# Front half of a hybrid DeltaNet and S5 block on eight cores: loads in one queue, order of U, decay product, y's rows by DMA

**Profile.** One profiled execution on the slowest core, in us unless ns is written; L12 is line 12 of the kernel. 1 busy time (PEld: TensorE's weight loads), 2 busy tenths in 40 slices (PEclk: granted clock), 3 DMA queues, 4 the chain that ended last, 5 costly groups with the idle time before them and its releaser, 6 DMA issues. The chain is left out here.

```text
span 710.5 us, 9913 instructions; the slowest of 8 cores (699.5 to 710.5 us)
## 1 busy us (share of the span) xinstructions
PE 632.6 (89%) x3482; PEld 476.5 (67%) x3482; DVE 479.6 (68%) x1303; ACT 262.4 (37%) x644; POOL 167.3 (24%) x130
## 2 busy tenths in 40 slices
PE   2849699599898899999999999999999999999974
PEld 2433599586485377877877887878778877575531
DVE  2689899847302225688888878888888788875132
ACT  3535410132031244644355345453563444322110
POOL 1023394473000113402213124032221211101000
PEclk9977688678886899999999999999999999999998
DMA  8846100013205383501203105021030030447573
GB/s 270 260 154 199 43 1 0 1 18 51 89 3 177 104 231 129 147 32 56 93 2 99 51 1 129 21 79 71 1 90 1 7 112 3 154 166 228 197 204 122
DMA packets 22787, 67.41 MB, mean 95 GB/s; under 512 B 7361, under 2 KB 7697, under 8 KB 21714
## 3 DMA queue, kind: packets, MB, share of 16 engines
q1 hardware_dynamic: 21216, 63.05, 29.2%
q10 hardware_dynamic: 1522, 3.72, 1.7%
HBM read 65.03 MB, written 0.56 MB: 92 GB/s over the span
## 5 line engine op out<-in xcount | busy, mean ns | idle before, releaser
L170 PE MATMUL ps<-hH,wH 128*128 128x512 f32 (+1 forms) x320 | 132.0, 412 | 1.6 <-PEq L1015 1.4
L172 PE MATMUL ps<-hH,wL 128*128 128x512 f32 (+1 forms) x320 | 118.5, 370 | 0.0
L171 PE MATMUL ps<-hL,wH 128*128 128x512 f32 (+1 forms) x320 | 118.1, 369 | 0.0
L165 POOL TENSOR_TENSOR wL<-raw,wH 128x1024 fp32r<-128x1024 f32 x27 | 65.5, 2429 | 176.3 <-ACT wH L160 176.3
L170 PEld LDWEIGHTS ps<-hH,wH 128*128 128x128 f32 x320 | 60.8, 190 | 10.9 <-issue 4.9
L172 PEld LDWEIGHTS ps<-hH,wL 128*128 128x128 f32 x320 | 60.3, 189 | 10.8
L1580 ACT ACTIVATE xs<-ps,cols 128x128 f32<-128x128 f32 x56 | 20.6, 367 | 118.1 <-PE ps L1433 118.0
L171 PEld LDWEIGHTS ps<-hL,wH 128*128 128x128 f32 x320 | 60.9, 190 | 4.3
L1758 DVE SCALAR_TENSOR_TENSOR kc<-cin_k,cw,kc 128x1024 f32<-128x1024 f32 x24 | 30.8, 1282 | 13.0 <-ACT kc L1513 12.4
L1706 POOL TENSOR_TENSOR dec<-dec,cst 128x128 f32<-128x128 f32 x8 | 3.6, 455 | 141.4 <-ACT dec L1558 141.4
L638 PE MATMUL ps<-wada,p 128*128 128x512 f32 x64 | 34.1, 691 | 2.2 <-DMA wada<-in_wada_dram 2.1
(11 more groups left out here) (410 smaller groups left out, 1399.0 us busy)
## 6 DMA issues: line engine op xcount, KB each, us to landing
raw<-in_w_dram SPq DMA_DIRECT2D x63, 512.0 KB, 4.6
wada<-in_wada_dram SPq DMA_DIRECT2D x8, 1024.0 KB, 6.6
rg<-g_scratch SPq DMA_DIRECT2D x8, 512.0 KB, 7.2
gtan<-in_wgate_dram SPq DMA_DIRECT2D x8, 512.0 KB, 4.2
xr<-in_x_dram ACTq DMA_DIRECT2D x5, 512.0 KB, 8.5
kc<-in_w_dram SPq DMA_DIRECT2D x4, 512.0 KB, 8.5
xr<-in_x_dram SPq DMA_DIRECT2D x3, 512.0 KB, 6.7
Y<-in_w_dram SPq DMA_DIRECT2D x2, 512.0 KB, 9.5
```

Of the source, the lines that this page charges most:

```text
L165: ins = eng.tensor_tensor(lo, raw_of(t), hi.bitcast(F32), ALU.subtract)
L170: pe.matmul(dst, lh, rh, start=first, stop=False)
L171: pe.matmul(dst, lh, rl, start=False, stop=False)
L172: return pe.matmul(dst, ll, rh, start=False, stop=last)
```

**Timings so far.**

| what | us |
|---|---|
| median of three executions | 705.61 (704.2 to 707.49) |
| the profiled execution | 712.58 |
| its span on the slowest core (core 4) | 710.5 |
| spans of the eight cores | 699.5 to 710.5 |
| TensorE busy | 632.6 (89%) |
| VectorE busy | 479.6 (68%) |
| ScalarE busy | 262.4 (37%) |
| GpSimd busy | 167.3 (24%) |

**Task.**

```python
mod = c @ w_ada + b_ada                      # shift, scale, gate
h = rmsnorm(x) * (1 + scale) + shift
proj = h @ w_in                              # qkv, z_a, beta_in, a_in, u_s5, z_b, gates
y_a = deltanet_branch(qkv, z_a, beta_in, a_in, ...)   # decay g, beta from a_in, beta_in
y = s5_scan(u_s5, ...)                       # states of 32 groups, then y = C x + D u
gy = gelu(y)
y_b = (gy * sigmoid(gy @ glu_w + glu_b) * silu(z_b)) @ w_proj_b
merged = sigmoid(gate_a) * y_a + sigmoid(gate_b) * y_b
out = rmsnorm(x + gate * (merged @ w_out)) * final_norm_w
```

**Patch.** All loads of x go through the queue of the modulation weights, each into a place of its own; the weights get six places in place of two. The S5 inputs b, c and d come behind. VectorE takes the table doubling and the fourth weight in another order, and folds the 1 of the scale into the bias. ScalarE alone copies U's banks, each as soon as its last product is done; VectorE copied four of eight. The decay and beta weights' high and low parts stand side by side, so that one product with hH gives both (32 rows), and VectorE adds them. The product with JSWAP stands between the first and the second group of y's taps. y's rows are moved by DMA within SBUF; before, TensorE gathered them with a selection matrix. Three of four tiles of the z_b product go to the first block's end.

```diff
-RX, RA = 3, 2
+RX, RA = 4, 4
...
+        def z_rows(pe, n):
+            t = TILES_ZB[n]
+            wait_landed(pe, t)
+            for kk in range(2):
+                k = 2 * n + kk
+                mm = pe.matmul(ps[:, 0, :], hO[:, k, :], raw_of(t)[:, kk * CW:(kk + 1) * CW], start=(k == 0), stop=(k == KT - 1))
+            mm.then_inc(w_used, 1)
...
@@ sync, first block @@
+                    def load_ada(u):
+
+                        m, half = ADA[u // 2]
+                        r = u % 2
+                        if u >= RA:
+                            sp.wait_ge(ada_in[u % RA], 16)
+                        if u >= 6:
+                            sp.wait_ge(ada_used, u - 3)
+                        sp.dma_start(ada_piece[u], a["wada"][2 * m + half][:, r * KT // 2:(r + 1) * KT // 2, :]).then_inc(ada_in[u % RA], 16)
                     for n in range(2):
+                        load_x(n)
                     sp.dma_start(cst[:, :, :], a["cst"]).then_inc(k_in, 16)
-                    sp.dma_start(xr[:, 2, :], a["x"][2]).then_inc(x_in[2], 16)
-                    for dst, n in ((s5p, "s5p"), (s5b, "s5b"), (s5c, "s5c"), (s5d, "s5d")):
-                        ap = dst[tuple([slice(None)] * len(a[n].shape))]
-                        sp.dma_start(ap, a[n]).then_inc(s5_in, 16)
-                    for f in range(2):
-                        load_ada(f)
+                    load_x(2)
+                    sp.dma_start(s5p[:, :, :], a["s5p"]).then_inc(small_in, 16)
+                    load_x(3)
+                    for n in range(4, NT):
+                        load_ada(n - 4)
+                        load_x(n)
                     sp.dma_start(mask[:, :], a["mask"]).then_inc(mask_in, 16)
-                    for f in range(2, 4):
-                        load_ada(f)
-                    for t in range(RW):
-                        load_w(sp, t)
+                    load_w(sp, 0)
+                    load_ada(4)
+                    load_ada(5)
+                    sp.dma_start(s5b[:, :, :, :], a["s5b"]).then_inc(s5_in, 16)
+                    load_ada(6)
+                    load_ada(7)
+                    load_w(sp, 1)
+                    load_w(sp, 2)
...
+                    for i in range(CT):
+                        sp.wait_ge(yo_done, 2 * i + 2)
+                        sp.dma_start(y4[:, i * P:(i + 1) * P],
+                                     yo[i % NY].rearrange("c j g i -> c j (g i)")).then_inc(y_moved[i % NY], 16)
@@ scalar, first block @@
-                        if n + RX < NT:
-                            act.dma_start(xr[:, n % RX, :], a["x"][n + RX]).then_inc(x_in[n % RX], 16)
...
-                    act.wait_ge(w_used, TILE_ZB)
-                    for jr in range(0, STEP, 2):
+                    for jr in range(STEP):
+                        if jr < STEP - 1:
+                            act.wait_ge(u_full, jr + 1)
+                        else:
+                            act.wait_ge(w_used, TILE_ZB)
                         act.activation(un[:, :, jr, :], ps[:, jr, :].rearrange("p (g i) -> p g i", i=GI), ACT.Copy).then_inc(un_done, 1)
@@ gpsimd, first block @@
-                    s5_params_pool(pool, bscr)
                     split_lo(pool, 0)
+                    pool.wait_ge(par, PAR_FACTOR)
+                    pool.wait_ge(s5_in, 16)
+                    for part in range(3):
+                        s5_params_pool(pool, bscr, part)
                     split_lo(pool, 1)
-                    for k in HL_POOL:
-                        h_lo(pool, k)
-
+                    h_lo(pool, HL_POOL[0])
                     split_lo(pool, 2)
+                    h_lo(pool, HL_POOL[1])
+
                     split_lo(pool, 3)
@@ tensor, first block @@
-                    for n in range(3):
+                    for n in range(NT):
+                        if n == 4:
+                            pe.wait_ge(ada_out, 1)
+                        if n >= 4:
+                            modulation(n - 4)
                         transpose_x(n)
...
+                    for u in range(4, 2 * len(ADA)):
+                        modulation(u)
+                    pe.wait_ge(ada_out, len(ADA) + 1)
+                    for k in range(KT):
+                        wait_h(k)
+                        for jr in range(STEP):
+                            mm = u_part(k, jr)
+                            if k == KT - 1:
+                                mm.then_inc(u_full if jr < STEP - 1 else w_used, 1)
+                        if k % 2 and k < KT - 1:
+                            mm.then_inc(w_used, 1)
...
-                                mm = product3(pe, ps[0:2 * HEADS, 6 + n, :], baH[:, k, :], baL[:, k, :], hH[:, k, n * HALF:(n + 1) * HALF],
-                                              hL[:, k, n * HALF:(n + 1) * HALF], k == 0, k == KT - 1)
+                                cols_, rows2, rows1 = slice(n * HALF, (n + 1) * HALF), ps[0:4 * HEADS, 6 + n, :], ps[0:2 * HEADS, 6 + n, :]
+                                if k < KT - 1:
+                                    pe.matmul(rows2, baP[:, k, :], hH[:, k, cols_], start=(k == 0), stop=False)
+                                mm = pe.matmul(rows1, baH[:, k, :], hL[:, k, cols_], start=False, stop=False)
+                                if k == KT - 1:
+                                    mm = pe.matmul(rows2, baP[:, k, :], hH[:, k, cols_], start=False, stop=True)
...
-                    for i in range(NY):
-                        y_taps(i)
+                    y_taps(0)
+                    pe.wait_ge(ba_copied, 1)
+                    for n in range(NT):
+                        tr = pe.transpose(ps[:, 2, n * 4 * HEADS:(n + 1) * 4 * HEADS], baT[:, n * P:(n + 1) * P], cst[0:4 * HEADS, IDENT, 0:4 * HEADS])
+                    tr.then_inc(ba_t, 1)
                     pe.wait_ge(state, 9)
                     pe.matmul(ps[:, 3, :], cst[:, JSWAP, :], flat(t2), start=True, stop=True).then_inc(J_full, 1)
+                    y_taps(1)
                     pe.wait_ge(state, 10)
-                    def y_rows(i):
...
-                        pe.wait_ge(yo_done, 2 * i + 2)
-                        for j in range(STEP):
-                            mm = pe.matmul(ps[:, YB, i * P:(i + 1) * P], sel[:, STEP - 1 - j:STEP - 1 - j + P], yo[i % NY][:, j, :, :].rearrange("c g i -> c (g i)"),
-                                           start=(j == 0), stop=(j == STEP - 1))
-                        mm.then_inc(y_turned, 1)
...
-                    y_rows(CT - 1)
+                    pe.wait_ge(own_ready, 1)
+                    for n in range(3):
+                        z_rows(pe, n)
@@ vector, first block @@
-                    dve.wait_ge(mod_done, 2 * f + 1 + f // 2)
-                    dve.tensor_tensor(modT[:, c0:c0 + 4], modT[:, c0:c0 + 4], bada[:, c0:c0 + 4], ALU.add).then_inc(mod_done, 1)
+                        dve.wait_ge(mod_done, 2 * f + 1)
+                        dve.scalar_tensor_tensor(modT[:, c0:c0 + 4], modT[:, c0:c0 + 4], 1.0 if m == SCALE else 0.0, bada[:, c0:c0 + 4],
+                                                 ALU.add, ALU.add).then_inc(mod_done, 1)
...
                     column_block(1)
-                    one_plus_scale(0, 5)
-                    normalise(7)
-                    table_double(ct, st_, 4)
...
                     h_lo(dve, KT // 2 - 1)
+                    table_double(ct, st_, 4)
                     column_block(2)
...
+                    wait_lo(dve, TILE_U + 2)
                     table_start(ct2, st2)
...
-                    dve.wait_ge(w_used, TILE_ZB)
-                    for jr in range(1, STEP, 2):
-                        dve.tensor_copy(un[:, :, jr, :], ps[:, jr, :].rearrange("p (g i) -> p g i", i=GI)).then_inc(un_done, 1)
@@ scalar, second block @@
+                    for n in range(NY):
+                        act.wait_ge(y_moved[n], 16 * CT // NY)
+                    act.activation(th4[:, :], y4[:, :], ACT.Square).then_inc(gelu_act, 1)
                     act.dma_start(cG[:, :], a["cT"]).then_inc(gate_in, 16)
-                    act.wait_ge(gate_zero, 1)
-                    act.dma_start(gateB[0:1, :], a["bgate"]).then_inc(gate_in, 16)
-                    act.activation(th4[:, :], yp, ACT.Square).then_inc(gelu_act, 1)
```

More of the change, by code:

```diff
@@ L105, in build_program @@
         cst = sb("cst", [P, NCONST, P])
+        raw_at = nc.sbuf_base
         raw = sb("raw", [P, RW, D])
+        hO = sb("hO", [P, KT, OWN])
+        own_ready = sem("own_ready")
+        y_at = nc.sbuf_base
         wH = sb("wH", [P, RS, D], F32R)
+        y4 = nc.alloc_sbuf_tensor_at("y4", [P, S5W], F32, offset=y_at)
         wL = sb("wL", [P, RS, D], F32R)
@@ L192, in build_program, with s5_step_size @@
         PAR_ANGLE, PAR_FACTOR, PAR_DONE = 11, 30, 68
-        def s5_step_size(act):
-            act.wait_ge(s5_in, 64)
+        def s5_step_size(act, small_in):
+            act.wait_ge(small_in, 48)
```

(138 more changed lines are left out.)

73 lines of the change are left out of this document (31 added, 42 removed).

**Predicted.** The prediction took VectorE's serial list, not TensorE, to limit the first 250 us of a 710.5 us span. Gains of 7 + 6 + 15 = 28 us, less 2, gave 705.6 - 26 = 679.6: 680 us, range 671 to 693.

**Outcome.** The edit saved 1.5% of the run time.

The changed kernel took 696.27 us in the median, the kernel before it 706.55 us in the same series: a ratio of 0.9852, interval 0.9819 to 0.9885. It is faster by 10.3 us, or 1.5%, and the time lies outside the range forecast. A change of less than 2% counts as the same here, a case to which the forecast gave 0.03. Both medians are over four executions; ratios, and all medians from here on, leave out disturbed executions.

The account below looks back on a forecast made before the run.

Parts of the forecast that it names:

- The front: Up to U's start: x arrives without gaps through one queue, VectorE reaches the last modulation block about 7 us earlier.
- Collision with GpSimd: VectorE's front: table doubling and GpSimd's S5 factors still collide, one reason no more than about 7 us is gained.
- U's copies by ScalarE alone: Ahead of U's transposes: copying bank by bank during the last k cuts TensorE's 7.81 us wait below 1, about 6 gained.
- Sixteen decay products fewer and J (the product with JSWAP) placed earlier: Decay stage: 16 of 48 products at 0.26 us go, 4.2 us; J ahead of second taps hides a wait; 6 together.
- y's rows by DMA: Up to gelu's transposes: selection products leave TensorE, z products no longer stand ahead; 15 us earlier, decay's 6 included.
- the z products fill the wait for the moved rows: After the last eviction: moving rows by DMA costs some 3 us, an estimate, which z products fill.
- Given back for colder TensorE stretches and a later weight: Deduction from the 28 us gain: 2 us for colder TensorE stretches and a later weight landing.
- The forecast's sum: Whole kernel: 7 + 6 + 15 = 28 us, 2 given back, so 26 us off 705.6.
- The forecast's counter-story: Front: x behind weights starves VectorE, S5 inputs stall tables 20 us, row moves wait 10: 707 us; same 0.03, slower 0.02.

**Why the prediction missed: the front lost 4 us where 7 were to be gained.**

The main cause of the outcome: the change gains about 12 us on cores with one clock (spans 701.2 to 689.4 us in the mean), because U's copies by ScalarE save 6.4 us (with the copies shared again the transposes of the S5 weights start at 152.5 us in place of 146.1) and the stretch from these transposes to gelu's is 12.4 us shorter (70.7 to 58.4 us); the reordered front costs 4 us at the start of U = h W_u, and the second block gives 3 us back, nearly all of it because some of its products run at half clock.

- **The front, forecast 7 us earlier: this is the step that failed.** The forecast said that one queue with free places lets x arrive without gaps, and that VectorE then gets to the last modulation block sooner. U started 3.8 us later on cores with the same clock, and 6.9 us later on the cores profiled as slowest. VectorE had hardly been waiting for x: of 18.5 us of its waits in the front, 3.1 had to do with a tile of x, 8.1 stood ahead of its first operation and 5.3 were eight round trips to GpSimd, which the change left as they were. The change made the first wait longer, 13.1 us for the S5 parameters, which one semaphore then counted together with c and the bias. Taking them off that wait moved U from 84.2 to 81.5 us in the mean over the cores; putting the whole front back in the old order moved it to 80.1, where it had been (79.9). The seven us of gain were in none of these kernels.
- **Collision with GpSimd.** The forecast kept it as a reason for not gaining more, and rightly. It is not the reason for the loss: with GpSimd's S5 factors moved away from VectorE's shifted rows of h, U started at 83.6 us in place of 84.2, as the collision then fell on the table steps.
- **U's copies by ScalarE alone, forecast 6 us.** Right in size: 6.4 us. The forecast read it as the end of a wait of 7.81 us. That wait moved: TensorE now waits 8.80 us for VectorE behind U's transposes in place of ahead of them. What is saved is four copies by VectorE and the transposes, which no longer stand behind the end of VectorE's list. Added to the front this made 13 us by the forecast and 2.3 us in the traces, all of the difference being the front's.
- **Sixteen decay products fewer and J (the product with JSWAP) placed earlier, forecast 6 us; with y's rows by DMA, 15 us.** Both terms were too large. From the transposes of the S5 weights to the products of the scan's states that go into y, 4.2 us were gained, where sixteen products at a spacing of 0.23 us make 3.7. To gelu's transposes it is 12.4 us. With y's rows back on TensorE these came 5.9 us later than in the changed kernel. Another 3 us have to do with hO, the own rows of h: VectorE now adds them up in the first block, so that TensorE no longer waits 2.62 us for them in the second. The forecast's rows came from a core whose clock was 0.81, while four others had 1.00: at 1.00 the decay products stood 0.23 us apart and not 0.26. It also said that the z products fill the wait for the moved rows. They did, but the second block begins only when they end, 2.1 us after the rows have landed, and TensorE then stands 3.88 us for gelu.
- **Given back for colder TensorE stretches and a later weight, forecast 2 us.** Between gelu's transposes and the heads' start 3.2 us are lost. On the slowest cores the GLU product waits 2.5 to 3.6 us for its weight, but in the mean of the four cores that had the full clock in both kernels it starts only 0.3 us later behind gelu's transposes than before (2.4 and 2.2 us). The rest is clock: GLU's eight products ran at a granted clock of 0.50 at first and took 5.1 to 5.5 us in place of 3.60, which is 1.8 us, and the sixteen products ahead of the heads took 9.0 us in place of 7.8, which is 1.3.

The forecast's sum was 26 us. The traces give 11.4 us at the heads' start (2.3 up to the S5 weights and 12.4 up to gelu's transposes, less 3.2), and the medians 10.3 us. Of the 14.6 us between 26 and 11.4, 10.8 are the front's, 2.6 the stretch up to gelu's and 1.2 the second block's. The forecast's counter-story, that ordering x behind the weights starves VectorE's early list, was right in that the front did get later. For the larger part it did so by a semaphore's count.

Open stays what the last 1.5 us of the front's loss at U are, and how much of the 4.2 us up to y's states is J's new place; neither was tried alone. The old front order gained about 3 us in time, but this was measured against the kernel with the S5 factors early and not against the changed kernel itself. How the 12.4 us split is shown for y's rows alone; the part of the decay products is a count, and that of hO is read from the trace.

**What to carry to other kernels.**

Before crediting a new load order, list what the engine that sets the end waits for: here only 3.1 of 18.5 us of its waits belonged to the loads that were reordered. When several small loads share a semaphore, the first reader waits for the last of them, so give the one that queues behind megabytes a semaphore of its own. And when products are moved ahead of a block's border, look at what starts only behind the border. Here gelu and the loads had to wait until the moved products ended; the product behind the gap then ran at half clock and took 5.1 to 5.5 us in place of 3.6.

**What the runs showed of the hardware.**

Two-input operations of VectorE beside GpSimd took turns with GpSimd's instructions, so that the cost went by the number of instructions and not by their size. A 128x64 step of 0.23 us took 1.07 to 1.31 us, as long as the GpSimd instructions of 1.06 to 1.39 us beside it. A 128x32 step took 2.22 us beside one of 2.40. A 128x1024 operation went from 1.2 to 2.1 us. By these numbers each instruction loses about as much, short or long, so that a list of short table steps loses the larger share; moving the S5 factors from the long rows to the short steps changed U's start by 0.6 us. Copies with one input were not spared: in the changed kernel two copies of 128x32, 0.20 us each when alone, took 1.99 and 2.33 us beside GpSimd instructions of 2.4 us.

U's products followed the clock only in part. In the kernel before they stood 0.263 us apart on a core with a granted clock of 0.81 and 0.245 us apart on one with 1.00, a ratio of 1.07 where the clocks differ by 1.23. The heads' products of the same size stood 0.23 us apart at 1.00. U's weight loads read hH with a stride of eight and took 0.32 us at 0.81 and 0.33 at 1.00, against 0.19 in the heads. Why the products stay at this pace was not tried.

Half clock doubled a product's time: 512 columns of float32 took 0.45 us each at a granted clock of 1.00 and 0.85 us at 0.50 (z and GLU products of both kernels). A row transfer of 64 KB within SBUF landed 2.3 to 2.4 us after its issue.
